# Expert stages of a two-layer diffusion step: the two-way branch written with named bodies, the lean body placed at a code block boundary

## What was changed

`either`, which writes the two-way branch on each of the five engines in both layers, no longer uses the language's If and Else. It reads the flag, branches to one of two bodies by name, and writes these as named bodies. At the end of the full body, ahead of the branch to the common end, stands an alignment to 256 instruction slots; behind that branch the lean body begins. The lean body gets a branch to the common end, which follows it directly. The unused argument `again` is dropped. No hint of a coming branch is written. The bodies' own instructions are the same.

```diff
@@ -605,20 +605,21 @@
                 if n >= 2 or (r, m) not in EXTRA_AT:
                     act.sem_inc(slot_free[at_ring(n0, offset_of(plan, n, r, m))[0]], 1)
 
-        def either(eng, layer, signals, body, again=None):
-
+        def either(eng, layer, signals, body):
+            name = f"{eng.engine.name}_{layer}"
             over = eng.value_load(flags[0:1, 2, 0:1], min_val=0, max_val=T)
-            with eng.If(over > 0):
+            eng.br_cond(over > 0, f"{name}_full", f"{name}_lean")
+            with nc.body(f"{name}_full", valid_engines=[eng.engine]):
                 body(FULL)
-            with eng.Else():
+                eng.addr_align(256, offset=0, max_nops=0)
+                eng.br(f"{name}_end")
+            with nc.body(f"{name}_lean", valid_engines=[eng.engine]):
                 body(LEAN)
-                for name in signals:
-                    eng.wait_ge(S(name), block_count(layer, len(LEAN) - 1))
-                    eng.sem_inc(S(name), len(FULL) - len(LEAN))
-                if again:
-                    name, done, more = again
-                    eng.wait_ge(S(name), done)
-                    eng.sem_inc(S(name), more)
+                for sig in signals:
+                    eng.wait_ge(S(sig), block_count(layer, len(LEAN) - 1))
+                    eng.sem_inc(S(sig), len(FULL) - len(LEAN))
+                eng.br(f"{name}_end")
+            nc.switch_bb(f"{name}_end")
 
         def transposes(pe, bk, srcs):
             for j, src in enumerate(srcs):
```

## The computation

```python
def moe_ffn(h, router_w, router_b, wg, wu, wd):
    x = h.reshape(b * length, d)
    scores = jax.nn.sigmoid((x @ router_w).astype(F32))
    biased = scores + router_b.astype(F32)
    group_score = lax.top_k(biased.reshape(-1, N_GROUPS, EXPERTS_PER_GROUP), TOP_K)[0].sum(-1)
    group_sel = jnp.argmax(group_score, axis=-1)
    in_group = (jnp.arange(N_EXPERTS) // EXPERTS_PER_GROUP)[None, :] == group_sel[:, None]
    _, idx = lax.top_k(jnp.where(in_group, biased, -jnp.inf), TOP_K)
    wts = jnp.take_along_axis(scores, idx, axis=-1)
    wts = wts / wts.sum(-1, keepdims=True)
    gates = ...   # wts at idx, zero elsewhere
    for e in range(N_EXPERTS):
        he = jax.nn.silu(x @ wg[e]) * (x @ wu[e])
        y = y + gates[:, e:e + 1] * (he @ wd[e])
    return y.reshape(b, length, d)
```

## Baseline

| what | value |
|---|---|
| median of 3 runs | 1005.17 us (1001.25 to 1009.77) |
| profiled execution | 1008.91 us, span 1007.1 us |
| TensorE (PE) busy | 933.2 us, 93% of the span |
| VectorE, ScalarE, GpSimd busy | 285.9, 232.2, 98.5 us |
| DMA | 299.22 MB, mean 297 GB/s |
| instruction fetch queue q8 | 54 packets, 0.88 MB |

### One profiled run, no edit

The page is one execution under the profiler, slowest core; times in us unless marked ns, Lnnn a source line. Parts: engine busy times, 40 slices in busy tenths (PEclk is TensorE's granted clock), DMA queues, the critical chain, the costliest instruction groups (busy, mean ns, idle before and its releaser), DMA issues. The chain is left out here.

```text
span 1007.1 us, 15386 instructions
## 1 busy us (share of the span) xinstructions
PE 933.2 (93%) x6284; PEld 520.5 (52%) x6284; DVE 285.9 (28%) x743; ACT 232.2 (23%) x591; POOL 98.5 (10%) x136
## 2 busy tenths in 40 slices
PE   7899989989699899999999999989999999898996
PEld 3344447865233333334788766767995343233333
DVE  1000114447100111014333365465427301011015
ACT  2110044432110101013233352132714110011003
POOL 0020000012000000000100013341112000000000
PEclk9999998999989999899999999999999999999999
DMA  9979794268977999999575550122437998999992
GB/s 374 398 275 431 286 374 169 85 236 345 426 293 277 429 427 428 428 427 425 234 279 195 181 238 2 44 99 102 179 116 303 393 428 349 428 428 430 427 421 79
DMA packets 23602, 299.22 MB, mean 297 GB/s; under 512 B 2720, under 2 KB 2848, under 8 KB 5600
## 3 DMA queue, kind: packets, MB, share of 16 engines
q1 hardware_dynamic: 22032, 292.07, 71.2%
q0 software_dynamic: 1488, 6.03, 1.8%
HBM read 294.95 MB, written 3.15 MB: 296 GB/s over the span
## 5 line engine op out<-in xcount | busy, mean ns | idle before, releaser
L685 PE MATMUL bank<-ring,arena 128*32 128x512 f32 (+1 forms) x1152 | 193.5, 600 | 11.7 <-DMA ring<-slots 11.7
L685 PEld LDWEIGHTS bank<-ring,arena 128*32 128x32 f32 (+1 forms) x1152 | 59.7, 124 | 138.9 <-issue 130.7
L715 PE MATMUL bank<-ring,arena 128*32 128x512 f32 (+1 forms) x608 | 105.3, 616 | 14.7 <-DMA ring<-slots 8.6
L958 DVE TENSOR_TENSOR arena<-arena,bank 128x256 f32<-128x256 f32 x28 | 11.8, 421 | 288.7 <-ACT arena L815 288.7
L1136 PE MATMUL bank<-act_t,ring 128*128 128x256 f32 x384 | 89.5, 387 | 0.4 <-DVE act_t L540 0.4
L1810 PE MATMUL bank<-ring,act_t 128*128 128x512 f32 x192 | 85.7, 599 | 0.3 <-ACT act_t L1989 0.3
L1136 PEld LDWEIGHTS bank<-act_t,ring 128*128 128x128 f32 x384 | 72.3, 193 | 14.6 <-issue 4.2
L715 PEld LDWEIGHTS bank<-ring,arena 128*32 128x32 f32 (+1 forms) x608 | 29.3, 125 | 73.5 <-issue 55.4
L1810 PEld LDWEIGHTS bank<-ring,act_t 128*128 128x128 f32 x192 | 35.4, 190 | 45.9 <-issue 44.7
L1048 PE MATMUL bank<-act_t,ring 128*128 128x128 f32 (+1 forms) x384 | 58.1, 310 | 0.0
L723 PE MATMUL bank<-arena 64*128 64x256 f32 x448 | 55.9, 389 | 1.8 <-ACTq L617 1.8
(11 more groups left out here) (343 smaller groups left out, 1127.3 us busy)
## 6 DMA issues: line engine op xcount, KB each, us to landing
ring<-slots SPq DMA_DIRECT2D x132, 2048.0 KB, 12.6
arena<-slots SPq DMA_DIRECT2D x2, 2048.0 KB, 8.5
ring<-slots SPq DMA_DIRECT2D x8, 512.0 KB, 9.8
act_t<-slots SPq DMA_DIRECT2D x2, 1024.0 KB, 8.6
o_delta<-slots SPq DMA_DIRECT2D x2, 1024.0 KB, 11.4
act_t<-x_t POOLq DMA_DIRECT2D x1, 1024.0 KB, 13.0
ring<-state POOLq DMA_DIRECT2D x1, 1024.0 KB, 5.2
out_st<-arena POOLq DMA_DIRECT2D x4, 256.0 KB, 2.8
```

The costliest lines, as they stand in the source:

```text
L685: last = pe.matmul(bk[to:to + wide, :], x[:, 4 * m + c, wide * e:wide * e + wide], w[c][:, 512 * t:512 * t + 512], start=(m == 0 and c == ...
L715: last = pe.matmul(bank[3][to:to + wide, :], ht[:, col + wide * e:col + wide * e + wide], w[f][:, 512 * t:512 * t + 512], start=(f == 0), ...
```

## On the chip

The kernel now needs 0.85% less time.

The changed kernel takes 996.67 us in the median of 16 runs (990.98 to 1002.83), against 1005.61 us for the kernel before (16 runs, 999.78 to 1013.06). The ratio is 0.9915, with a 95% interval of 0.9889 to 0.994. That is 8.5 us less, 6.0 to 11.2 by the interval. The profiled execution took 990.98 us, at the low end of its kernel, and the one of before 1008.91 us, above the median of its own, so the two spans (989.2 and 1007.1 us) lie further apart than the kernels do.

The account below looks back on a forecast made before the run. The prediction took TensorE, busy 93% of the span, to bound the kernel. Layer 0 would save 9.7 us, layer 1 and the padding about nothing: 1005.2 - 9.7 is 995.5, said as 996 us, range 990 to 1005.

Parts of the forecast that it names:

- The reading of the idle time: Layer 0, seventeenth chunk matmul: 7.18 us released by "issue", read as code loading, the body starting just ahead of a block's end.
- The next block's fetch: Lean body at a block's start: the next block is asked for long before needed, so layer 0's 7.18 us should go.
- the price of the hole: First chunk matmul to last combine: layer 0's 200.96 us should become like layer 1's 191.26, 9.7 us less.
- its starting time: The whole kernel's time before the change, 1005.2 us, from which the forecast took 9.7 us.
- The hole costs more than its idle time: Layer 0: the next seven matmuls take 5.49 us, where 16 had taken 7.13; about 2.3 us lost.
- the stream would not take the gain back: Weight stream behind layer 0's idle time: its engines idle 14 us because the ring is full, which covers the shift.
- The forecast way to slower: Fresh-block jump or lean body's end branch stalls in both layers, adding 9.7 us in layer 1: 1015 us; slower 0.08.

## Review

### Why the prediction was right

**The cause.** The kernel became 8.5 us faster because TensorE's lean body, the one that both layers branch to, no longer begins in the last slots of a code block (256 instruction slots) in layer 0. Before, the weight load of the body's first matmul ran at 271.76 us of the profile and the matmul itself only at 278.71, at the end of an idle time of 7.18 us, the hole, in which TensorE waited for no engine, semaphore or data transfer. With the alignment taken from TensorE and left on the other four engines, the hole came back (5.14 us) and the ratio to the kernel before was 0.9995 (0.996 to 1.003). With the alignment put on TensorE alone, it was 0.9887 (0.9806 to 0.9967), and there was no hole. With TensorE's lean body placed two instructions ahead of a block's end in both layers, layer 1 got a hole as well (5.26 us in layer 0, 5.00 in layer 1), and the kernel took 1013.21 us, 1.0061 of before (1.002 to 1.0101).

**The reading of the idle time.** The prediction took "issue" in that matmul's row, with nothing else waited for, for a code fetch, and the lone weight load for a body that starts just ahead of a block's end. Both held: begun two instructions ahead of a block's end, where one fits the kernel before, the body ran its first matmul whole and the hole stood before the second. In the same run a packet of the instruction queue passed in the 272 to 274 us window, and the matmul came at 275.59. One reading of a row was off: the prediction counted the 7.18 us from the lone weight load, but they run from the end of the matmul ahead of it (271.53 us); from the weight load to its matmul it is 278.71 - 271.76 = 6.95 us.

**The next block's fetch.** The prediction said that with the body at a block's start the next block is asked for long before it is needed. The instruction queue's packets of 16 KB bear this out. Around the branch two of them come one after the other. Before, the first started at 269.15 us and the second at 276.12; with TensorE's code unchanged and only the other engines aligned, at 267.82 and 273.44; in the changed kernel, where nothing waits for the second, at 262.14 and 267.82. So the second starts 5.6 to 7.0 us after the first with and without a hole. The alignment did not make the fetch faster: it gave TensorE work to do meanwhile. The shorter of the two holes (5.14 us against 7.18) goes with the shorter distance.

The Trainium skill (Runtime: NRT & Kernel Launch, section on instruction fetch mechanics) says that code comes in blocks of 256 instructions and that a taken branch to a far target stalls on the fetch of the target's block.
**The size.** The step that was somewhat off is the price of the hole. The prediction took 9.7 us, the difference of the two stages in one profiled execution (200.96 and 191.26 us). In the two profiles exactly that came off (layer 0's stage now takes 191.23 us), but the hole is not always so long: with the same TensorE code it was 5.14 us in another execution, and that stage took 198.39 us. The medians differ by 8.94 us and the ratio says 8.5. The profiled execution of the kernel before (1008.91 us) stood above its median (1005.61 us). That the forecast of 996 us lies within 0.7 us of the 996.67 measured is in part luck: the saving was put about 1 us too high, and its starting time, the median of three runs, stood 0.4 us lower than that of 16.

**What the hole drags behind it.** The hole costs more than its idle time, as forecast. The seven matmuls after it took 5.49 us, where the 16 ahead of it took 7.13. The granted clock (column PEclk) shows why; these are the windows of the kernel before ahead of the hole and behind it:

```profile
264.40:271.50 7.10, 7.10 (x20) 2.96 (x16) 0.42 (x1) 2.17 (x4) 2.02 (x1) 1.00 1.00 420
...
278.70:283.00 4.30, 4.29 (x6) 1.71 (x6) 0.00 (x0) 0.60 (x1) 0.00 (x0) 0.50 1.00 427
```

TensorE ran at 2.4 GHz ahead of the hole, and at 1.2 GHz in the first 4.3 us after it had stood idle.

**The weight stream.** The prediction said that the stream would not take the gain back, since its engines idled for 14 us behind the hole with the ring full. It held: TensorE's waits for weights behind layer 0's branch went from 7.2 to 6.4 us, and the stream's share from 300 to 320 us from 0.65 to 1.00. The transfers had been held up by slots that were given back late: one wait of SyncE for a slot that ScalarE gives back, once TensorE's matmuls have let it go on, took 25.2 us before and 14.5 us after the change.

**The rest.** The named bodies cost and bring nothing: without the alignment line, the program is instruction for instruction the one of before. The forecast way to slower, a jump to a fresh block that stalls in both layers, did not come about. What the runs leave open is why the packet of the block behind the target starts only 5.6 to 7.0 us after the target's. The packets themselves took 1.0 to 1.1 us each, so the time passes ahead of the packet and not while it moves. Whether it is asked for late or held up behind the weights' packets, no run tells apart.

### What to carry to other kernels

When a dominant engine has an idle time that nothing but "issue" ended, just behind a branch, ask where the branch's target lies in its code block, and compare the same branch elsewhere in the program, which may stand luckier. Pad the target so that enough instructions follow it in its block to cover the fetch of the next; the middle of a block did as well here as its start (one run, 995.49 us against 996.67). Do it on the engine whose work has no break: the same alignment on the other four engines measured 0.9995.

### What was not expected of the hardware

The far jump itself left hardly a mark on TensorE. In the changed kernel the 24 matmuls across the branch take 10.71 us in layer 0 and 10.57 us in layer 1. The packet of the target's block started at 262.14 us in layer 0, while the 16 matmuls ahead of the branch (from 257.61, 7.1 us) still ran, and the body's first weight load came at 264.62, idle for 0.70 us where the others stood idle for 0.24. So this fetch was covered by matmuls already on their way, with little to spare; the fetch of the block behind it, needed within two instructions, cost 5.0 to 7.2 us of idle time.
